# Gated linear attention on one core: another layout of the scaled keys and another cut of the score matmuls

**Trace summary.** How to read it: one execution, slowest core, us unless ns; L and a number is a source line. 1 busy time by engine, 2 the same in 40 slices (tenths; PEclk the granted TensorE clock), 3 DMA queues, 4 the chain that set the end, 5 groups by cost and what they waited for, 6 DMA issues and landing times. The chain is left out here.

```text
span 1934.0 us, 23734 instructions
## 1 busy us (share of the span) xinstructions
PE 1742.5 (90%) x7974; PEld 1397.9 (72%) x7974; DVE 848.5 (44%) x1628; ACT 575.1 (30%) x1491; POOL 401.3 (21%) x519
## 2 busy tenths in 40 slices
PE   1997898899999854897979999999999999989998
PEld 1875676777777643686866688888888888867886
DVE  3868533356565444333322423433333444344443
ACT  3622211155545431223322502222222233122211
POOL 1866000000000022675840001222222122000000
PEclk9998998999999977898989999999999999999999
DMA  7445554445454298554631333333333333265653
GB/s 182 127 128 168 149 152 124 128 137 150 138 156 142 70 274 301 180 174 137 179 93 50 125 98 112 112 107 120 106 118 101 112 101 99 82 204 148 195 182 109
DMA packets 325154, 269.40 MB, mean 139 GB/s; under 512 B 84840, under 2 KB 264872, under 8 KB 325048
## 3 DMA queue, kind: packets, MB, share of 16 engines
q1 hardware_dynamic: 308568, 257.49, 43.8%
q10 hardware_dynamic: 16480, 10.56, 1.8%
HBM read 161.49 MB, written 106.49 MB: 139 GB/s over the span
## 5 line engine op out<-in xcount | busy, mean ns | idle before, releaser
L2116 PE MATMUL odd_acc<-ht_hi,odd_w_hi 128*128 128x512 f32 x800 | 333.0, 416 | 9.8 <-DVE odd_w_lo L1958 9.8
L2116 PE MATMUL odd_acc<-ht_lo,odd_w_hi 128*128 128x512 f32 x800 | 314.4, 393 | 0.0
L2116 PE MATMUL odd_acc<-ht_hi,odd_w_lo 128*128 128x512 f32 x800 | 312.9, 391 | 0.0
L1063 PE MATMUL ev_acc<-ht_hi,ev_w_hi 128*128 128x512 f32 x576 | 244.9, 425 | 1.4 <-DVE ht_lo L785 1.4
L1063 PE MATMUL ev_acc<-ht_lo,ev_w_hi 128*128 128x512 f32 x576 | 227.9, 396 | 0.0
L1063 PE MATMUL ev_acc<-ht_hi,ev_w_lo 128*128 128x512 f32 x576 | 227.4, 395 | 0.0
L2116 PEld LDWEIGHTS odd_acc<-ht_hi,odd_w_hi 128*128 128x128 f32 x800 | 150.8, 189 | 51.0 <-DVE odd_w_lo L1958 10.0
L2116 PEld LDWEIGHTS odd_acc<-ht_lo,odd_w_hi 128*128 128x128 f32 x800 | 150.4, 188 | 33.4
L2116 PEld LDWEIGHTS odd_acc<-ht_hi,odd_w_lo 128*128 128x128 f32 x800 | 151.0, 189 | 29.8
L1970 DVE TENSOR_TENSOR odd_stage<-odd_acc,rms_rows 128x512 f32<-128x512 f32 x96 | 66.4, 692 | 227.4 <-PE odd_acc L2116 227.4
L1567 PE MATMUL out_acc<-wo_hi,mix_hi 128*128 128x512 f32 x256 | 107.2, 419 | 47.2 <-POOL mix_lo L1459 41.7
(11 more groups left out here) (296 smaller groups left out, 3158.5 us busy)
## 6 DMA issues: line engine op xcount, KB each, us to landing
odd_gl_in<-scr_heads SPq DMA_DIRECT2D x32, 640.0 KB, 4.3
mix_raw<-scr_mix SPq DMA_DIRECT2D x32, 512.0 KB, 4.1
scr_heads<-odd_stage SPq DMA_DIRECT2D x64, 256.0 KB, 2.0
odd_w_raw<-od_w_in SPq DMA_DIRECT2D x48, 256.0 KB, 3.5
ev_s_tables<-scr_s_tables SPq DMA_DIRECT2D x32, 320.0 KB
ev_w_raw<-ev_w_in SPq DMA_DIRECT2D x36, 256.0 KB, 4.5
ev_x_tile<-x SPq DMA_DIRECT2D x16, 512.0 KB, 3.8
ev_s_cos_sin<-scr_s_cos_sin SPq DMA_DIRECT2D x32, 256.0 KB
```

The source lines that it names most:

```text
L1063: mm = pe.matmul(acc[n % 3][:], w[j][:, k, :], h[:, k, t], start=(k == 0 and r == 0), stop=(k == KT - 1 and r == 2))
L2116: mm = pe.matmul(acc[n % 4][:], w[j][:, k, :], h[:, k, t], start=(k == 0 and q == 0), stop=(k == KT - 1 and q == 2))
```

**Old kernel.**

- median of 3 runs: 1935.79 us (1934.17 to 1936.89)
- the profiled execution's own time: 1935.79 us
- its span in the trace: 1934.0 us
- busy in the span: PE / PEld / DVE / ACT / POOL: 90% / 72% / 44% / 30% / 21%

**Task.**

```python
cum = jnp.cumsum(log_a.reshape(shp_k), axis=2)          # inside a chunk
cum_last = cum[:, :, -1]
qg = qf * jnp.exp(cum)
att = jnp.einsum('bcihd,bcjhd->bchij', qg, kf * jnp.exp(-cum))
att = jnp.where(causal, att, 0.0)                       # lower triangle of a chunk
o_intra = jnp.einsum('bchij,bcjhe->bcihe', att, vf)
kv = jnp.einsum('bcjhd,bcjhe->bchde', kf * jnp.exp(cum_last[:, :, None] - cum), vf)
def step(state, inp):
    decay, kv_c = inp
    return decay[..., None] * state + kv_c, state
_, s_prev = lax.scan(step, init, ...)
o_inter = jnp.einsum('bcihd,cbhde->bcihe', qg, s_prev)
o = o_intra + o_inter
```

**Change tried.** One tile of three key copies for each pair (keys of chunk 0, the same keys times `ea`, keys of chunk 1) becomes two tiles: `kn`, all keys of the block in their order, and `ka`, the first-chunk keys times `ea`. Before, two score matmuls each had 128 stationary columns (two adjoining copies) and 64 moving columns (one chunk's queries). Now one matmul has all 128 keys against all 128 queries, and a second one, with 64 stationary columns (`ka`) and 64 moving columns, writes over the quadrant of first-chunk keys and second-chunk queries. VectorE and GpSimd do the same operations on tiles with other addresses.

```diff
-        qg = at("gl_qg", 14, [P, 2, GB])
-        qs, ks = at("gl_qs", 16, [P, 2, 2, 2, CHUNK]), at("gl_ks", 18, [P, 2, 2, 2, CHUNK])
-        kk = at("gl_keys", 20, [P, 2, 2, 3, CHUNK])
+        qg, kn = at("gl_qg", 14, [P, 2, GB]), at("gl_kn", 16, [P, 2, GB])
+        qs, ks = at("gl_qs", 18, [P, 2, 2, 2, CHUNK]), at("gl_ks", 20, [P, 2, 2, 2, CHUNK])
+        ka = at("gl_ka", 22, [P, 2, 2, CHUNK])
...
-                    g.tensor_tensor(ks[:, s, :, 0], kk[:, s, :, 1], eb, ALU.mult).then_inc(s_parts, 1)
-                    g.tensor_tensor(ks[:, s, :, 1], kk[:, s, :, 2], eb, ALU.mult).then_inc(s_parts, 1)
+                    g.tensor_tensor(ks[:, s, :, 0], ka[:, s], eb, ALU.mult).then_inc(s_parts, 1)
+                    g.tensor_tensor(ks[:, s, :, 1], chunks(kn[:, s])[:, :, 1], eb, ALU.mult).then_inc(s_parts, 1)
...
-                    v.tensor_tensor(kk[:, s, :, 0::2], chunks(x4[:, s, 1]), chunks(e2[:]), ALU.mult).then_inc(qk, 1)
+                    v.tensor_tensor(kn[:, s], x4[:, s, 1], e2[:], ALU.mult).then_inc(qk, 1)
                     dve.wait_ge(qk, 4 * i + 2)
-                    v.tensor_tensor(kk[:, s, :, 1], kk[:, s, :, 0], ea, ALU.mult).then_inc(qk, 1)
+                    v.tensor_tensor(ka[:, s], chunks(kn[:, s])[:, :, 0], ea, ALU.mult).then_inc(qk, 1)
...
-                    for q in range(2):
-                        pe.matmul(ps_att[:, q * CHUNK:(q + 1) * CHUNK], kk[:, s, p, q:q + 2].rearrange("p a t -> p (a t)"),
-                                  qg[:, s, p * P + q * CHUNK:p * P + (q + 1) * CHUNK], start=True, stop=True)
+                    pe.matmul(ps_att, kn[:, s, t], qg[:, s, t], start=True, stop=True)
+                    pe.matmul(ps_att[0:CHUNK, CHUNK:P], ka[:, s, p], qg[:, s, p * P + CHUNK:(p + 1) * P], start=True, stop=True)
                     pe.transpose(ps_kv[:, 0], ks[:, s, p].rearrange("p a t -> p (a t)"), ident[:])
```

**After the run.** The edit cost 0.74% of the run time.

The changed kernel takes 1949.6 us in the median of 4 runs (1947.04 to 1952.97) against 1936.34 us before, which is now also a median of 4 runs. The medians differ by 13.3 us. Over all executions on record, slow ones left out, the ratio is 1.0074, with a 95% interval of 1.006 to 1.0087. The profiled execution took 1952.74 us, some 3 us above the median, and its span in the trace is 1950.9 us.

A forecast was written before the change was run, and what follows sets the result against it. TensorE was taken to bound the stage of the pairs; -0.01 to +0.05 us a pair gave -0.6 to +3.2 us in 64 pairs. Taking the lower part, it predicted 1935.5 us, range 1931.0 to 1939.5.

The forecast's parts named there:

- TensorE alone sets the time in the stage of the pairs: Stage of the pairs: PE busy 50.00 of 50.00 us, VectorE and GpSimd 20 and 11, so only TensorE's cost counts, 64 times.
- passes of 64 moving columns are bounded by the loads and not by the columns: Old score matmuls: four passes take 0.10 us each, bounded by loading the next 128 stationary columns; 128-column transposes start every 0.11 us.
- a narrower load can shorten a pass: Small score matmul: a 64-column load is 53 ns shorter (137 against 190), so its first pass takes 0.05 to 0.11 us.
- the sum: Score matmuls of a pair: large one 0.22 us, small one's passes 0.05 to 0.11 and 0.11; 0.38 to 0.44 against 0.39.
- a draining of the first matmul ahead of the second: Between the two score matmuls: second waits for first to drain, 0.17 us a pair, 10.9 us in all; any slower end 0.12.

**Why the prediction was wrong.**

The forecast was no measurable change, 1935.5 us with a range of 1931.0 to 1939.5; the kernel after took 1949.6 us.

**The cause.** The second score matmul has 64 stationary columns and stands between matmuls of 128. Its load, and the 128-column load of the transpose behind it, start only when the trace has their own matmul start. With 128 columns in its place, both loads start about 0.11 us ahead of their matmuls, and so are hidden by the pass before. With the same moving columns but 128 stationary columns the kernel took 1935.45 us, as much as before the change (ratio 0.999 to 1.001), with part of the scores wrong; with 64 columns it took 1949.6 us. Per pair the loss is 0.09 us ahead of the small matmul (0.31 us from the large one's start, 0.22 in the run with 128 columns), 0.09 us in it (0.26 against 0.17) and 0.04 us in the transpose behind it (0.16 against 0.12): 0.22 us, and 0.21 us by the length of the stage from the first pair's transpose to the last pair's (486.5 us before, 500.0 us after).

**What held.** The prediction said that TensorE alone sets the time in the stage of the pairs: the 13.5 us by which the stage grew are, within the noise, the 13.3 us by which the medians differ. It also said that passes of 64 moving columns are bounded by the loads and not by the columns: with 128 stationary columns for the second matmul, half as many moving columns again cost nothing (1935.45 us against 1935.48). And a narrower load can shorten a pass, as the sum had it: with 96 stationary columns the small matmul took 0.14 us to the next start, against 0.17 with 128.

**The step that failed.** The sum for a pair took the loads of the small matmul and of the transpose behind it as hidden behind the pass ahead of each, and so priced the two passes of the small matmul at 0.16 to 0.22 us together. They took 0.26 us, the two passes of the large matmul 0.31 us where the sum had 0.22, and the transpose 0.16 us where it took 0.11 before. A load that is shorter by 56 ns (134 against 190) is worth nothing if it starts 0.20 us late: in the kernel after it starts at 1406.58 us, where the pass ahead of it starts at 1406.38, the start that a hidden load would have.

**The row that had told it.** The prediction took the duration of a 64-column load, 137 ns, from the attention of the even layer, and passed over the last columns of the same row: 13.2 us of idle time before those loads, 10.4 of them with nothing that the profile shows as the releaser ("issue"). That row counts the idle time ahead of the step down to 64 columns; that of the step back stands in the row of the 128-column loads behind them (13.3 us, 11.5 of them "issue"). The timeline of the weight loads of the kernel before shows both, and that of PE the two matmuls that they belong to:

```profile
410.45 0.19 PEld L1063 LDWEIGHTS ev_acc<-ht_lo,ev_w_hi 128*128 128x128 f32 x1
410.99 0.20 PEld L1151 LDWEIGHTS ev_bank<-ev_at_probs_turned,ev_at_v_by_key 128*64 128x64 f32 x4 [0.35 <-issue]
411.58 0.73 PEld L1124 LDWEIGHTS ev_bank<-ev_at_keys,ev_at_q 128*128 128x128 f32 x4 [0.39 <-issue]
```
```profile
411.00 0.65 PE L1151 MATMUL ev_bank<-ev_at_probs_turned,ev_at_v_by_key 128*64 128x256 f32 x4
411.58 1.13 PE L1124 MATMUL ev_bank<-ev_at_keys,ev_at_q 128*128 128x256 f32 x4
```

The load of 64 columns comes 0.35 us after the one ahead of it has ended, and the load of 128 columns behind it 0.39 us after. Loads of equal width in the projection leave gaps of 0.03 to 0.04 us (one starts at 410.23 with 0.19 us, the next at 410.45). But the gap alone isn't proof, since a load of 128 columns behind others of 128 has one like it a few microseconds earlier:

```profile
405.34 0.30 PEld L1107 LDWEIGHTS ev_bank<-ev_s_u,ev_s_tables 128*128 128x128 f32 x2 [0.38 <-issue]
```

That load starts 0.03 us ahead of its matmul (405.37). The two loads at a step start with theirs, within 0.01 us: 410.99 for 411.00, 411.58 for 411.58. If the loads and the matmuls of the whole trace before are matched in their order, 95 of the 98 loads whose width differs from that of the load ahead (the narrow ones have 64, 16 or 8 columns) start within 0.01 us of their own matmul, and only 95 of the 7875 loads of equal width.

**The rival that came nearest.** The prediction did name a draining of the first matmul ahead of the second as the strongest way to a slower end, at 0.17 us a pair and 1946.7 us; measured were 0.21 us and 1949.6 us. It gave any slower end a chance of 0.12. That its price came near is in part luck: it was one wait ahead of the small matmul, where the runs show 0.09 us, and the rest of the loss comes at the step back. It also put two mechanisms in one sentence, the other stationary shape and the writing over a quadrant. The runs part them: with the small matmul writing to another PSUM bank, over nothing, the stage still took 499.9 us, as in the changed kernel (500.0). And the same small matmul issued once more cost 0.42 us a pair where it stood behind the first transpose, with a step of its own down and back, but 0.13 us where it stood right behind the first one.

The Trainium skill, TensorEngine Tiling (Array Packing), states under Key Properties that a change of the tiling mode, not just of the tile, drains TensorE. The trace agrees with that, at 0.21 us a pair for the step to 64 columns and the step back, if these steps are such changes of mode; that they are is inferred. The modes that the Trainium skill lists in TensorEngine Tiling (Array Packing), Available Configurations, have 128, 64 or 32 columns. That 96 columns cost no such step here (0.47 us from the first score matmul to the second transpose, against 0.73 with 64 and 0.51 with 128) fits a 96-column operand running in the mode of 128, though the trace doesn't show the mode itself. What a late load waits for inside the array isn't shown by any run, nor whether the 64 stationary columns bring it about or the 64 output partitions that go with them. Shown are that the loads start late, and that they do so with 64 columns and not with 96 or 128.

**What to carry to other kernels.**

Among matmuls with 128 stationary columns, a single one of 64 columns is no saving: it made a pair 0.21 us longer here, while with 128 columns in its place the kernel took as long as before. (In that run the added columns spoiled part of the scores; in the kernel before, the second operand was filled up with the second chunk's own keys, which gives right ones.) Group matmuls of one width together where you can: a second one beside the first cost 0.13 us, a separate one 0.42. In a trace, compare the start of a weight load with the start of its own matmul, and don't look at its duration alone: a load that starts with its matmul, and not ahead of it, is the mark of this. Idle time that the profile puts down to "issue" is a hint at most: it also stands before some loads of equal width (0.38 us at 405.34), and for the small matmul of the changed kernel the row of its loads names no releaser at all (6.4 us of idle time before 106 loads, 0.06 us each). PE itself shows as busy all the while.

**What the runs showed of the hardware that was not expected.**

With 96 stationary columns for the second matmul the kernel was faster than before the change, 1929.41 us against 1933.66 (ratio 0.9981, 0.9972 to 0.9991), and by 4.4 us in the stage, though it streams half as many moving columns again in the scores. The second matmul's loads took 164 ns, against 192 with 128 columns and 134 with 64. With 96 columns part of the scores is wrong, so this shows a price and is no kernel to use as it stands.
